# The rest of three feed-forward blocks in front of the fifth chunk, in both feed-forwards

## What was changed

In both feed-forwards the rest of three blocks (its up and down stages) is worked after the fourth chunk, and the fifth chunk comes last, with its down stage of eight blocks. Loads, products, ScalarE's and VectorE's work follow the new order, and the squares for the next norm are taken in the down stage of the fifth chunk. In the second feed-forward the loop over five chunks becomes a loop over four and one chunk as code of its own.

```diff
@@ -329,8 +329,9 @@
             return v[:, SEQ:T].rearrange("p (b s) -> p b s", s=DS)
 
         def unit_floats(u):
-            for end in (U_MIX, U_END):
-                if end - KB // 2 <= u < end:
+            for first in (U_F1, U_F2):
+                at = first + 4 * CH_U + TAIL * 4
+                if at <= u < at + KB // 2:
                     return TU
             return UNIT
 
@@ -391,12 +392,22 @@
                     with sp.Fori(0, 2) as i:
                         down_eight(u, turns + i * 2, c * CB, i * (CB * P), group + 4 + i if mod_down else None)
 
+                def tail(u):
+                    for s in range(TAIL):
+                        for n in range(4):
+                            columns(u, None, (gate, up)[n // 2], n % 2, (CHUNKS * CB + s) * P)
+                            u += 1
+                    for n in range(KB // 2):
+                        load(u, None, down[:, CHUNKS * CB:FB, n * 2 * P:(n + 1) * 2 * P], (TAIL, 2 * P))
+                        u += 1
+                    return u
+
                 if with_mod:
                     up_pair(u0, None, 0, 8, RAW)
                     chunk(u0, 0, 0, 8, True, True, 1)
                     with sp.Fori(1, 4) as c:
                         chunk(u0, c * 12, c, c * 6 + 8, True, True)
-                    u = u0 + 4 * CH_U
+                    u = tail(u0 + 4 * CH_U)
                     with sp.Fori(0, 3) as i:
                         up_pair(u, i * 2, 4 * CB * P + i * (2 * P), i + 32)
                     up_pair(u + 3 * 8, 0, 4 * CB * P + 3 * 2 * P, None)
@@ -404,16 +415,9 @@
                     with sp.Fori(0, 2) as i:
                         down_eight(u, i * 2, 4 * CB, i * (CB * P), None)
                 else:
-                    with sp.Fori(0, CHUNKS) as c:
+                    with sp.Fori(0, 4) as c:
                         chunk(u0, c * 12, c, 0, False, False)
-                u = u0 + CHUNKS * CH_U
-                for s in range(TAIL):
-                    for n in range(4):
-                        columns(u, None, (gate, up)[n // 2], n % 2, (CHUNKS * CB + s) * P)
-                        u += 1
-                for n in range(KB // 2):
-                    load(u, None, down[:, CHUNKS * CB:FB, n * 2 * P:(n + 1) * 2 * P], (TAIL, 2 * P))
-                    u += 1
+                    chunk(tail(u0 + 4 * CH_U), 0, 4, 0, False, False)
 
             for g in range(8):
                 for n in range(MODS):
@@ -613,28 +617,33 @@
                                    group + 4 + i if mod_down else None)
                     return u + KB, g + KB
 
+                def tail(u, g):
+                    for s in range(2 * TAIL):
+                        project(u, None, g, None, h0, freed_before)
+                        u, g = u + 2, g + 1
+                    for n in range(KB // 2):
+                        arrive(u, None)
+                        for m in range(2):
+                            free_bank(g, None, freed_before)
+                            for j in range(TAIL):
+                                pe.wait_ge(a_ready, a0 + 4 * CB + j + 1)
+                                last = products(bank(g), u, j, 2 * P, m * P, a_hi[:, j, :], a_lo[:, j, :], j == 0,
+                                                j == TAIL - 1)
+                            g += 1
+                        last.then_inc(unit_done, 1)
+                        u += 1
+                    return u, g
+
                 if with_mod:
                     with pe.Fori(0, 4) as c:
                         chunk(u0, c * 12, g0, c * 8, c * CB + a0, c * 6 + 8, True, True)
-                    u, g = chunk(u0 + 4 * CH_U, 0, g0 + 4 * CH_G, 0, a0 + 4 * CB, 32, True, False)
+                    u, g = tail(u0 + 4 * CH_U, g0 + 4 * CH_G)
+                    chunk(u, 0, g, 0, a0 + 4 * CB + TAIL, 32, True, False)
                 else:
-                    with pe.Fori(0, CHUNKS) as c:
+                    with pe.Fori(0, 4) as c:
                         chunk(u0, c * 12, g0, c * 8, c * CB + a0, 0, False, False)
-                    u, g = u0 + CHUNKS * CH_U, g0 + CHUNKS * CH_G
-                for s in range(2 * TAIL):
-                    project(u, None, g, None, h0, freed_before)
-                    u, g = u + 2, g + 1
-                for n in range(KB // 2):
-                    arrive(u, None)
-                    for m in range(2):
-                        free_bank(g, None, freed_before)
-                        for j in range(TAIL):
-                            pe.wait_ge(a_ready, a0 + CHUNKS * CB + j + 1)
-                            last = products(bank(g), u, j, 2 * P, m * P, a_hi[:, j, :], a_lo[:, j, :], j == 0,
-                                            j == TAIL - 1)
-                        g += 1
-                    last.then_inc(unit_done, 1)
-                    u += 1
+                    u, g = tail(u0 + 4 * CH_U, g0 + 4 * CH_G)
+                    chunk(u, 0, g, 0, a0 + 4 * CB + TAIL, 0, False, False)
 
             ffn(U_F1, G_F1, 0, 0, 0, True)
             sum_of_squares(1)
@@ -924,29 +933,45 @@
                         down_eight(u, turns + i * 2, group + 4 + i if mod_down else None)
                     return u + KB, g + KB
 
+                def tail(u, g):
+                    for s in range(TAIL):
+                        for n in range(4):
+                            finished(u)
+                            if n == 1:
+                                silu(g, s)
+                            split(u + SPLIT)
+                            u += 1
+                        g += 2
+                    for n in range(KB // 2):
+                        finished(u)
+                        split(u + SPLIT)
+                        u += 1
+                    return u, g + KB
+
+                def last_down(u, group):
+                    if group is not None:
+                        copy_group(group)
+                    for n in range(KB):
+                        finished(u)
+                        if u + SPLIT < U_END:
+                            split(u + SPLIT)
+                        square(n, norm, x_done, x0 + CHUNKS * KB + n + 1)
+                        u += 1
+
                 if with_mod:
                     with act.Fori(0, 4) as c:
                         chunk(u0, c * 12, g0, c * 6 + 8, True, True)
-                    u, g = chunk(u0 + 4 * CH_U, 0, g0 + 4 * CH_G, 32, True, False)
+                    u, g = tail(u0 + 4 * CH_U, g0 + 4 * CH_G)
+                    with act.Fori(0, 4) as i:
+                        up_pair(u, i * 2, g, i + 32)
+                    last_down(u + CB * 4, None)
                 else:
-                    with act.Fori(0, CHUNKS) as c:
+                    with act.Fori(0, 4) as c:
                         chunk(u0, c * 12, g0, 0, False, False)
-                    u, g = u0 + CHUNKS * CH_U, g0 + CHUNKS * CH_G
-                for s in range(TAIL):
-                    for n in range(4):
-                        finished(u)
-                        if n == 1:
-                            silu(g, s)
-                        split(u + SPLIT)
-                        u += 1
-                    g += 2
-                for n in range(KB // 2):
-                    finished(u)
-                    if u + SPLIT < U_END:
-                        split(u + SPLIT)
-                    for m in range(2):
-                        square(2 * n + m, norm, x_done, x0 + CHUNKS * KB + 2 * n + m + 1)
-                    u += 1
+                    u, g = tail(u0 + 4 * CH_U, g0 + 4 * CH_G)
+                    with act.Fori(0, 4) as i:
+                        up_pair(u, i * 2, g, None)
+                    last_down(u + CB * 4, None)
 
             ffn(U_F1, G_F1, 0, 1, True)
             rms(1)
@@ -1260,14 +1285,15 @@
                         split(u + SPLIT, turns)
                         u += 1
 
-                def down_eight(u, turns, g, gturns, m, group):
+                def down_eight(u, turns, g, gturns, m, group, last=None):
                     for n in range(8):
                         finished(u, turns)
                         update(m + n, g, vector, plus(g - freed_before, gturns, ACC))
                         g += 1
                         if group is not None and n == 7:
                             add_mod(group)
-                        split(u + SPLIT, turns)
+                        if last is None or u + last * RAW + SPLIT < U_END:
+                            split(u + SPLIT, turns)
                         u += 1
 
                 def chunk(u, turns, g, gturns, count, group, mod_up, mod_down):
@@ -1279,32 +1305,44 @@
                         down_eight(u, turns + i * 2, g, gturns + i * 2, i * 8, group + 4 + i if mod_down else None)
                     return u + KB, g + KB
 
+                def tail(u, g):
+                    for s in range(TAIL):
+                        for n in range(4):
+                            finished(u)
```

(46 more changed lines are left out.)

## The program it belongs to

```python
def _swiglu(h, wg, wu, wd):
    return (jax.nn.silu(h @ wg) * (h @ wu)) @ wd

def _layer(x, c, conv_buf, h0, pos, attend, p):
    mod = (jax.nn.silu(c) @ ada_w + ada_b).reshape(B, N_MOD, 1, D_MODEL)
    sh1, sc1, gt1, sh2, sc2, gt2, sh3, sc3, gt3 = [mod[:, i] for i in range(N_MOD)]
    h = _rmsnorm(x, g1) * (1 + sc1) + sh1
    x = x + 0.5 * gt1 * _swiglu(h, f1g, f1u, f1d)
    h = _rmsnorm(x, g2) * (1 + sc2) + sh2
    # mixer: conv and RG-LRU heads beside windowed attention
    x = x + gt2 * (jnp.concatenate([lru_out, attn_out], axis=-1) @ w_out)
    h = _rmsnorm(x, g3) * (1 + sc3) + sh3
    x = x + 0.5 * gt3 * _swiglu(h, f2g, f2u, f2d)
# and a final RMSNorm
```

## Where the time went without the edit

| | before |
|---|---|
| median of 3 runs | 2481.06 us |
| the profiled execution, its time and its span | 2478.2 us, 2475.6 us |
| TensorE products busy | 2379.7 us (96%) |
| VectorE busy | 1176.4 us (48%) |
| ScalarE busy | 937.9 us (38%) |
| GpSimd busy | 156.4 us (6%) |
| read from device memory | 476.53 MB, 195 GB/s over the span |

### One profiled run, no edit

How to read it: one execution, slowest core, us unless ns; L and a number is a source line. 1 busy time by engine, 2 the same in 40 slices (tenths; PEclk the granted TensorE clock), 3 DMA queues, 4 the chain that set the end, 5 groups by cost and what they waited for, 6 DMA issues and landing times.

```text
span 2475.6 us, 46733 instructions
## 1 busy us (share of the span) xinstructions
PE 2379.7 (96%) x17250; PEld 2258.6 (91%) x17250; DVE 1176.4 (48%) x2036; ACT 937.9 (38%) x1235; POOL 156.4 (6%) x195
## 2 busy tenths in 40 slices
PE   6699999999999999997999998999999999999997
PEld 2289999999999999997999898999999999999997
DVE  1333443543443443447676745445454454454545
ACT  3233233233233322334466634433333433434334
POOL 3200000000000000004021212000000000000002
PEclk9699999999999999998999998999999999999999
DMA  9999888888888889543545353454555555555552
GB/s 358 372 306 268 260 259 258 256 257 258 259 257 259 258 270 278 146 144 95 145 119 152 95 167 105 138 156 143 151 152 144 150 155 144 145 153 149 156 146 83
DMA packets 704800, 480.57 MB, mean 194 GB/s; under 512 B 15349, under 2 KB 628361, under 8 KB 704377
## 3 DMA queue, kind: packets, MB, share of 16 engines
q1 hardware_dynamic: 702432, 470.74, 63.8%
q0 software_dynamic: 1776, 6.26, 0.8%
q10 hardware_dynamic: 530, 2.76, 0.3%
HBM read 476.53 MB, written 5.13 MB: 195 GB/s over the span
## 4 chain that ended last, share of the span: by engine, by line
PE 87%; DMA 4%; DVE 4%; ACT 2%; issue 1%; SPq 1%; POOL 0%; DVEq 0%; POOLq 0%; ACTq 0%
PE ps L486 27%; PE ps L488 27%; PE ps L487 27%; PE ps L497 4%; DMA work<-in_ada_w 4%; DVE lo L1121 1%; DMA raw<-in_ffn_w_up 1%; PE ps L472 1%; DVE h_lo L1167 1%; SPq L348 0%; DVE work L1156 0%; SPq L359 0%; PE ps L750 0%; ACT hi L828 0%; DVE x L1231 0%
## 5 line engine op out<-in xcount | busy, mean ns | idle before, releaser
L486 PE MATMUL ps<-h_hi,hi 128*128 128x320 f32 x3456 | 1080.2, 313 | 24.7 <-DVE h_lo L1167 14.1
L487 PE MATMUL ps<-h_lo,hi 128*128 128x320 f32 x3456 | 1072.5, 310 | 0.0
L488 PE MATMUL ps<-h_hi,lo 128*128 128x320 f32 x3456 | 1072.3, 310 | 0.0
L1121 DVE TENSOR_TENSOR lo<-raw,hi 128x1024 fp32r<-128x1024 f32 (+1 forms) x608 | 736.1, 1230 | 561.3 <-ACT hi L828 544.4
L828 ACT ACTIVATE hi<-raw 128x1024 fp32r<-128x1024 f32 (+1 forms) x608 | 623.2, 1049 | 885.6 <-PE ps L488 734.5
L486 PEld LDWEIGHTS ps<-h_hi,hi 128*128 128x128 f32 x3456 | 653.1, 189 | 39.5 <-issue 25.9
L487 PEld LDWEIGHTS ps<-h_lo,hi 128*128 128x128 f32 x3456 | 653.4, 189 | 0.2
L488 PEld LDWEIGHTS ps<-h_hi,lo 128*128 128x128 f32 x3456 | 653.1, 189 | 0.0
L486 PE MATMUL ps<-a_hi,hi 128*128 128x320 f32 x1376 | 426.4, 310 | 1.8 <-DVE a_lo L1249 1.3
L488 PE MATMUL ps<-a_hi,lo 128*128 128x320 f32 x1376 | 425.2, 309 | 0.0
L487 PE MATMUL ps<-a_lo,hi 128*128 128x320 f32 x1376 | 425.2, 309 | 0.0
(11 more groups left out here) (196 smaller groups left out, 973.1 us busy)
## 6 DMA issues: line engine op xcount, KB each, us to landing
raw<-in_ffn_w_gate SPq DMA_DIRECT2D x172, 512.0 KB, 4.1
raw<-in_ffn_w_up SPq DMA_DIRECT2D x172, 512.0 KB, 5.1
raw<-in_ffn_w_down SPq DMA_DIRECT2D x160, 512.0 KB, 4.7
mod_raw<-in_ada_w SPq DMA_DIRECT2D x144, 512.0 KB, 8.4
work<-in_ada_w SPq DMA_DIRECT2D x144, 512.0 KB, 8.3
raw<-in_w_in SPq DMA_DIRECT2D x56, 512.0 KB, 3.7
raw<-in_w_out SPq DMA_DIRECT2D x32, 512.0 KB, 3.9
raw<-in_ffn_w_down SPq DMA_DIRECT2D x16, 384.0 KB, 2.9
```

What stands on the lines that cost most here:

```text
L486: mm(out, w_hi, r_hi, start=first, stop=False)
L487: mm(out, w_hi, r_lo, start=False, stop=False)
L488: return mm(out, w_lo, r_hi, start=False, stop=last)
L1121: v.tensor_tensor(lo_slot(u)[:, 0:n], raw_slot(u)[:, 0:n], hi_slot(u)[:, 0:n], ALU.subtract).then_inc(lo_done, 1)
```

## A guess before measuring

TensorE was taken to bound both feed-forwards, with VectorE behind it in the first's last down stage. Savings of 5.0 and 1.2 us, less 0.2 for a code copy, gave -6.0 us: 2475.0 us, range 2470.5 to 2479.5.

## Timing with the edit

| | before | after |
|---|---|---|
| median | 2480.54 us (7 runs) | 2471.33 us (7 runs, 2470.22 to 2472.98) |
| profiled execution: time, span | 2478.2 us, 2475.6 us | 2471.33 us, 2469.5 us |
| TensorE products busy | 2379.7 us | 2377.9 us |
| VectorE busy | 1176.4 us | 1169.3 us |
| GpSimd busy | 156.4 us | 166.8 us |

What follows compares the result with a forecast made beforehand.

Steps and rivals of the forecast that it cites:

- VectorE's backlog in front of the sum of squares: Three-block down stage: a unit costs VectorE about 3.4 us against TensorE's 2.65, so its work ends behind the products.
- 5.0 us at the end of the first feed-forward: Before the mixer: the tail falls from 7.9 us to about 2.9 us, saving 5.0 us.
- the tail behind the last product: First feed-forward's end: last product near 1145.6, last sum of squares at 1153.5, a tail of 7.9 us.
- 2.9 us were to be left: After the first feed-forward's last product: split (1.05) or update (0.85), square with wait (0.55), addition (1.28); about 2.9 us.
- 1.2 us at the end of the second: Second feed-forward's end: one update and one addition less cut 3.8 us to about 2.6, saving 1.2 us.
- the 0.85 us set for one: Time allowed for one VectorE update after the last product: 0.85 us.
- No stall from the light stage in the middle: Moved three-block stage: VectorE needs 2.8 us for each of its last four units, four tiles lie ready; TensorE shouldn't wait.
- 0.2 us for one more copy of code: Fifth chunk's own code in the second feed-forward: 0.2 us taken off the gain.
- The clock, one or two us or nothing, left out of the sum: After the pause, 1150 to 1170: clock of 0.57; a shorter pause may give back one or two us, or nothing.
- VectorE's pace held it back there: Behind the pause: VectorE's making of the next operand sets the pace, so the clock may give back nothing.
- The way to the other side: Changes of stage and loops: TensorE stalls several us per feed-forward, using up the gain, 2484 us; slower 0.04.

## Afterwards

### Why the prediction was right, and which terms were mis-sized

The forecast was 2475.0 us, 6.0 us faster, in a range of 2470.5 to 2479.5. Measured were 2471.33 us, 9.2 us faster. The direction was right, and so was the main mechanism, VectorE's backlog in front of the sum of squares. The gain was larger than forecast, in the traces mainly by the clock, which the forecast had left out of its sum.

**The main cause.** In the kernel before, the last down stage of a feed-forward was the one of three blocks: eight units of 18 products, with two updates of VectorE each, while GpSimd added the squares for the next norm. Those additions slowed VectorE's weight splits beside them from 1.22 to 1.88 us, and VectorE ended the first feed-forward far behind TensorE: the last product ended at 1146.10 us, the last update at 1150.98. TensorE waited 7.44 us for the sum of squares. Two runs show that this is the cause and not the order as such. With GpSimd's additions cut to one column, in the old order, the splits took 1.22 us, the wait 3.13 us, and the kernel 2472.4 us, beside 2479.6 us for the kernel before in the same comparison. With only the four last splits moved behind that stage, the wait fell to 3.91 us, though 2.4 us were lost again behind it, and the kernel took 2477.2 us. The new order puts the additions beside units of 24 products, in which VectorE has time left, and the split there starts ahead of the addition and keeps its 1.22 us: the wait is 3.12 us.

Below, each stretch from the 5001st product to the last, in us less than in the kernel before, from the product starts in the traces. The first 5000 products are left out, as the opening stretch, in which ada_w is read, wanders by 3 us between traces of the same code. The -1.56 us of the mixer with the new order in the second feed-forward only is one wait of a product for a split weight, 4.04 us between product starts instead of 2.48 in that execution, in code that is the same in all.

| stretch | new order in both | in the first only | in the second only | four splits late | additions cut |
|---|---|---|---|---|---|
| to the first feed-forward's last product | 0.77 | 0.77 | 0.02 | 0.77 | 0.76 |
| pause in front of the sum of squares | 4.32 | 4.32 | 0.00 | 3.53 | 4.31 |
| sum of squares and wait for the mixer's operand | 0.64 | 0.01 | 0.01 | -2.43 | 0.64 |
| mixer | 0.15 | 0.14 | -1.56 | -0.17 | -0.03 |
| sum of squares and pause behind the mixer | 0.64 | 0.01 | 0.01 | 0.01 | 0.64 |
| second feed-forward's products | 0.05 | 0.04 | 0.03 | 0.05 | 0.01 |
| sum of squares and pauses behind them | 2.07 | 0.60 | 1.43 | 0.62 | 0.62 |
| final transposes | -0.36 | -0.10 | -0.23 | -0.01 | -0.05 |
| sum | 8.28 | 5.79 | -0.29 | 2.37 | 6.90 |

Point by point:

- *5.0 us at the end of the first feed-forward.* The size is right: 0.77 + 4.32 = 5.1 us, and the trace with the new order there alone has the same two numbers. Two of its parts were off and nearly cancel with the 0.77 us, so the closeness is partly luck. The forecast put the tail behind the last product at 7.9 us, as it took TensorE to be busy without a break from 1140 us to its last product; the wait was 7.44 us. TensorE also waited inside the stage, once, 0.54 us at 1143.23 in the trace of before: the update that frees its next bank ended reading it at 1142.92 + 0.21, late for the same backlog (the profile itself names no releaser here, so this is read from the times and the code). With the additions cut this wait is gone. And of the tail 2.9 us were to be left, with 1.28 us for the last addition. It was 3.12 us, as that addition took 1.54 us beside the last split.
- *1.2 us at the end of the second.* Slightly small: 1.43 us, with the new order there alone. The saved update was dearer than the 0.85 us set for one: in the trace of before its last step took 0.64 us, beside an addition of GpSimd, where it takes 0.23 us if none is under way as it starts. So the last two updates start 1.21 us apart.
- *No stall from the light stage in the middle.* Right. The stretch to the first feed-forward's last product is not longer but 0.77 us shorter, and the second feed-forward's products take 918.2 us in either order.
- *0.2 us for one more copy of code.* Not there: 918.27 against 918.22 us.
- *The clock, one or two us or nothing, left out of the sum.* This is the term that was mis-sized. The traces show 0.64 + 0.64 + 0.6 = 1.9 us of it, in the three sums of squares. The product that sums the squares took 1.43 us at a granted clock of 0.50 (1.2 GHz) in the trace of before and 0.81 us at 1.00 (2.4 GHz) in that of after, 0.6 us each time. The forecast looked for it in the products behind the pause. There the whole mixer gave 0.15 us, less than it differs between traces of the same code. As the forecast said it might, VectorE's pace held it back there: in the trace of after the clock rose some five products sooner than in that of before, and TensorE then waited 0.40 us for VectorE's operand, so that the mixer's 25th product starts 6.39 us behind its first in both.

Not all of these 1.9 us belong to the change. With the new order in the first feed-forward alone, the pause was the same 3.4 us between product starts, and the sum's product still ran at 0.50. With the additions cut and the second feed-forward untouched, the sum behind the mixer ran fast. In the three kernels whose second feed-forward has its old order, the last stretch was 0.6 us shorter all the same. And the same product for the first norm, near 60 us and long before anything that was changed, took 1.43 us in the traces of before and after and 0.81 us in that with the new order in the first feed-forward alone. So whether this product still meets the full clock differs between executions of the same code, and how much of the 1.9 us the change brings on average stays open.

What the order gives by itself is 0.77 + 4.32 + 1.43 = 6.5 us, against the 6.2 us that the forecast had for the same two places. The rest of the 8.3 us in the traces is the 1.9 us of the clock, 0.2 us in the mixer and the second feed-forward, and -0.36 us in the final transposes, which no run explains. The first comparison gave 9.2 us; against the later set of runs of the kernel before it is 8.3 us, as in the traces.

The way to the other side that the forecast named, stalls at the changes of stage and 2484 us, shows in no trace.

### What to carry to other kernels

Where a stage is the last in front of a barrier, count what every helper engine does for each unit of the bottleneck there, with the durations that hold while all of them run: VectorE's backlog came from splits of 1.88 us that took 1.22 us in the stage before it. Put the light rest of a loop in the middle, if the buffers absorb it there (here TensorE lost nothing by it), and end with the stage in which the helpers have slack. To move the helpers' work behind the last product is a weaker cure: the four late splits shortened one wait by 3.5 us and lengthened the next by 2.4.

### What the runs showed of the hardware

VectorE's split and GpSimd's addition, both with two operands in SBUF, slow each other, and the one that starts second pays. In the kernel before, an addition was under way when a split began: the split took 1.88 us instead of 1.22. The next addition began during the split and paid in its turn, 1.66 us instead of 0.88:

```profile
1147.38 0.92 POOL L1543 TENSOR_TENSOR work<-work 128x320 f32<-128x320 f32 x1 [0.66 <-ACT work L850]
1147.51 1.88 DVE L1121 TENSOR_TENSOR lo<-raw,hi 128x1024 fp32r<-128x1024 f32 x1
1148.45 1.66 POOL L1543 TENSOR_TENSOR work<-work 128x320 f32<-128x320 f32 x1
```

In the kernel after the split began first, and only the addition paid. GpSimd's timeline of the kernel after, beside splits and, below, after the last split:

```profile
2435.19 1.56 POOL L1581 TENSOR_TENSOR work<-work 128x320 f32<-128x320 f32 x1 [1.96 <-ACT work L859]
2438.73 0.88 POOL L1581 TENSOR_TENSOR work<-work 128x320 f32<-128x320 f32 x1 [1.97 <-ACT work L859]
```

So the same two instructions cost VectorE 0.66 us or nothing, by the order in which they start; in a unit with slack the cost falls on GpSimd, which has 1.96 us to spare. The Trainium skill, "SBUF — State Buffer", section "SBUF: two separate sides", says that the port pair that VectorE and GpSimd share is "an **exclusive lock**, not a bandwidth split", taken for a whole instruction by whichever comes first, also by a VectorE operation with two SBUF inputs against a GpSimd one that reads SBUF. The trace agrees: the split that started at 1148.60 kept its 1.23 us, and the addition that started at 1149.01 ended at 1150.55, close to the split's end plus 0.88 us alone, 1150.71.
